# Memory rows of a decoder layer turned on chip in place of a second load, small tensors packed closer, and two more places for weights

## The edit

- **Memory rows.** The input `memN` and its load are gone. `mN` is made from `mT`: 16 turns of 128x128 on PE in four batches of four (`turn_memory`), each batch copied from its PSUM bank to `mN` by ACT (`memory_turned`). Batch 0 stands behind the residual of the own rows, ahead of the turns of `yH`; batch 1 in the first norm behind the shift rows, where one of the two unused matmuls goes; batches 2 and 3 behind the `xq` matmuls, ahead of the turns of `xqH`.
- **Where `mN` lies.** In the ring place of `("upa", 0)`. `HELD` keeps that place out of the rotation until `("ff", 12)`, which SP issues once the mix has read `mN` (`pm_ps`).
- **Packing.** The small tensors of the middle stage (`q_dec`, `zT`, `attn`, `oT`, `hc4`, ...) move together or into the scratch area at `XT`. This frees 8 KB at `AT + 40`, where the tiles' split weights lay, once the last key tile is done.
- **Two more places.** `AT + 40` goes to `("mix", 0)`, issued after `sp.wait_ge(win_ps, N_WIN)`; `GT + 8`, where `mN` was loaded, goes to `("xk", 0)`, issued after the last `z_ps`. The other fresh loads move by one or two in the stream, so that each wait by hand now stands before a later load.
- **xown.** The load of the own rows moves on POOL's queue from the last key tile to the last `z_ps`, since its place is now free only later.
- Some semaphores are merged (`qconv_done` into `conv_done`, `osq_ps` into `sq_ps`, `kc_ps` into `h_ps`); who waits for what stays.

```diff
+MEMORY_ORDER, MEMORY_BANK = ((0, 0), (1, 0), (0, 1), (1, 1)), (1, 4, 1, 6)
-FRESH = {("cmp", 1): 6, ("upb", 0): 7, ("xq", 0): 8, ("xq", 1): 9, ("xq", 2): 10, ("xq", 3): 11, ("xk", 0): 12, ("xk", 1): 13,
-         ("xk", 2): 14, ("xk", 3): 15, ("xv", 0): 16, ("xv", 1): 17, ("ff", 10): 18, ("ff", 11): 19}
+FRESH = {("cmp", 1): 6, ("upb", 0): 7, ("mix", 0): 8, ("xq", 1): 9, ("xq", 2): 10, ("xq", 3): 11, ("xk", 0): 12, ("xk", 1): 13,
+         ("xk", 2): 14, ("xk", 3): 15, ("xv", 0): 16, ("xv", 1): 17, ("xv", 2): 18, ("xv", 3): 19, ("ff", 11): 20}
+HELD = {("ff", 12): ("upa", 0)}
...
+        elif load in HELD:
+            slot.append(slot[PLACE[HELD[load]]])
+            before.append(None)
         else:
+            if STREAM[oldest] in HELD.values():
+                oldest += 1
...
-        SLOT_AT = [RT + 8 * n for n in range(NRING)] + [BT + 8, BT, AT, BT + 16, 9.25, GT + 32, GT + 16, GT + 24, XT + 8, XT + 16,
-                                                        AT + 8, AT + 16, GT, GT + 8]
+        SLOT_AT = [RT + 8 * n for n in range(NRING)] + [BT + 8, BT, AT + 40, AT, BT + 16, 9.25, GT + 8, GT + 32, GT + 16, GT + 24,
+                                                        XT + 8, XT + 16, AT + 8, AT + 16, GT]
+        mN = slots[SLOT[PLACE["upa", 0]]].rearrange("p (m d) -> p m d", m=2)
...
             sp.wait_ge(kq_ps, 1)
-            loads(("upb", 0), ("xq", 0))
+            loads(("upb", 0), ("mix", 0))
+            sp.wait_ge(win_ps, N_WIN)
+            loads(("mix", 0), ("xq", 1))
             sp.wait_ge(z_ps, 2 * H)
-            load(PLACE["xq", 0])
+            load(PLACE["xq", 1])
...
+            sp.wait_ge(z_ps, H * len(LEVELS))
+            load(PLACE["xk", 0])
             sp.wait_ge(own_turned, 3)
             sp.wait_ge(wt_ps, H)
-            load(PLACE["xq", 3])
+            load(PLACE["xk", 1])
             sp.wait_ge(st_ps, R - 1)
-            load(PLACE["xk", 0])
+            load(PLACE["xk", 2])
...
             sp.wait_ge(pm_ps, 4)
-            loads(("ff", 11), ("down", 0))
+            loads(("ff", 12), ("down", 0))
...
             pool.wait_ge(z_ps, H * len(LEVELS))
-            pool.dma_start(mN[:, :, :], memN).then_inc(mem_loaded, 16)
+            pool.dma_start(xown[:, :], x_own).then_inc(xown_loaded, 16)
...
+            def turn_memory(batch, bank):
+                m, half = MEMORY_ORDER[batch]
+                if batch == 0:
+                    pe.wait_ge(mem_loaded, 16)
+                    pe.wait_ge(orn_done, 1)
+                for j in range(4):
+                    last = turn(pb[bank][:, chunk(j)], mT[:, 4 * half + j, chunk(m)], ident)
+                last.then_inc(mt_ps, 1)
...
             residual(7, xown)
+            turn_memory(0, MEMORY_BANK[0])
...
+                if n == 1:
+                    pe.wait_ge(turn_done, 2)
+                    pe.wait_ge(mn_done, 1)
+                    turn_memory(1, MEMORY_BANK[1])
                 if n < 3:
-                    for _ in range(2):
+                    for _ in range(n):
                         mm(pb[bank_pair[0]][:, 0:256], ident, cst[:, 0:256], start=True, stop=True)
...
             halves(2, lambda k: xnT[:, k % 4, k // 4, :], "xq", 4, turned=TURN_N1)
+            for batch in (2, 3):
+                turn_memory(batch, MEMORY_BANK[batch])
...
+                pe.wait_ge(mn_done, (2, 3, 4, 4)[h])
                 half_load(4 + h, lambda k: xqT[:, k % 4, k // 4, :], "xk", h, h, h)
...
-            pe.wait_ge(mem_loaded, 32)
             mem_scores(0)
...
+            def memory_turned(batch):
+                m, half = MEMORY_ORDER[batch]
+                act.wait_ge(mt_ps, batch + 1)
+                act.wait_ge(ring_used, used("upa", 0))
+                act.activation(mN[:, m, 512 * half:512 * half + 512], pb[MEMORY_BANK[batch]], ACT.Copy).then_inc(mn_done, 1)
...
             turned(TURN_Q, xqT, (3, 0))
+            for batch in (2, 3):
+                memory_turned(batch)
```

More of the change, by code:

```diff
@@ L131, in link, with build @@
         self.wait()
-def build(nc, xT, x_own, pos, w_abg, stream, ffn_main, ffn_rest, ffn_down, w2, memT, memN, table, out):
+def build(nc, xT, x_own, pos, w_abg, stream, ffn_main, ffn_rest, ffn_down, w2, memT, table, out):
     ctx = ExitStack()
@@ L215, in build @@
         gB = reg("gB", [P, 512], AT + 30)
-        xown = reg("xown", [P, 512], AT + 32)
+        xown = reg("xown", [P, 512], XT + 6)
         qraw = reg("qraw", [P, 512], XT + 16)
@@ L230, in build @@
[L230 to L236, removed]
+        q_dec = reg("q_dec", [P, H, T], AT + 35)
+        zT = reg("zT", [P, H, T], AT + 36)
+        qnT = reg("qnT", [P, H, T], XT + 25)
+        q_t2 = reg("q_t2", [P, H, T], AT + 38)
+        attn = reg("attn", [P, H, T], AT + 34)
@@ L237, in build @@
+        expq = reg("expq", [P, H, T], XT + 25)
+        oT = reg("oT", [P, H, T], AT + 37)
+        kcmpT = reg("kcmpT", [P, 32], AT + 33.25)
+        kcmp_t = reg("kcmp_t", [P, 32], AT + 33.375)
+        hcmpT = reg("hcmpT", [P, 64], AT + 33.5)
+        hc4 = reg("hc4", [P, P], AT + 32)
+        vcmp = reg("vcmp", [32, HD], AT + 32.5)
+        pc = reg("pc", [P, 2, 32], AT + 33)
+        pcT = reg("pcT", [32, 2 * P], AT + 39)
         w2s = reg("w2s", [P, 2, HD], XT + 24)
-        o_sq = reg("o_sq", [P, H, T], AT + 36)
@@ L239, in build @@
-        obT = reg("obT", [P, H, T], AT + 37)
-        gain_rows = reg("gain_rows", [P, 512], AT + 34)
+        o_sq = reg("o_sq", [P, H, T], AT + 39)
+        obT = reg("obT", [P, H, T], AT + 38)
+        gain_rows = reg("gain_rows", [P, 512], XT + 6)
         yH = reg("yH", [P, 512], AT + 24)
         yT = reg("yT", [P, 4, 2, T], AT + 26)
-        xn = reg("xn", [P, 512], AT + 42)
-        xnT = reg("xnT", [P, 4, 2, T], AT + 44)
-        xqH = reg("xqH", [P, 512], AT + 46)
+        xn = reg("xn", [P, 512], AT + 36)
@@ L247, in build @@
+        xnT = reg("xnT", [P, 4, 2, T], AT + 38)
+        xqH = reg("xqH", [P, 512], XT + 24)
         xqT = reg("xqT", [P, 4, 2, T], BT + 24)
-        hT = reg("hT", [P, JF, 2, T], AT + 36)
+        hT = reg("hT", [P, JF, 2, T], AT + 24)
         mT = reg("mT", [P, KD, ML], GT)
-        mN = reg("mN", [P, 2, D], GT + 8)
         qkH = reg("qkH", [P, XH, 512], XT)
@@ L320, in build @@
             "z_ps", "zi_done", "x_ps", "xi_done", "y_ps", "yi_done", "wt_ps", "wt_done"))
-        v_ps, v_done, st_ps, st_done, o_ps, osq_done, osq_ps, orn_done, oa_done = (sem(k) for k in (
-            "v_ps", "v_done", "st_ps", "st_done", "o_ps", "osq_done", "osq_ps", "orn_done", "oa_done"))
+        v_ps, v_done, st_ps, st_done, o_ps, osq_done, orn_done, oa_done = (sem(k) for k in (
+            "v_ps", "v_done", "st_ps", "st_done", "o_ps", "osq_done", "orn_done", "oa_done"))
         cs_ps, cs_sub, cs_exp, cs_p, ct_ps, ct_done = (sem(k) for k in ("cs_ps", "cs_sub", "cs_exp", "cs_p", "ct_ps", "ct_done"))
@@ L332, in build @@
         pm_ps, pm_done = sem("pm_ps"), sem("pm_done")
+        mt_ps, mn_done = sem("mt_ps"), sem("mn_done")
         ff_silu, ff_done, ht_ps, ht_done = (sem(k) for k in ("ff_silu", "ff_done", "ht_ps", "ht_done"))
@@ L472, in _ @@
             pool.wait_ge(win_ps, N_WIN)
-            pool.dma_start(xown[:, :], x_own).then_inc(xown_loaded, 16)
             pool.wait_ge(a2_done, H)
@@ L792, in _ @@
             mm(pb[6][:, 0:32], w2s[:, 0, :], hcmpT[:, 0:32], start=True, stop=True)
-            mm(pb[6][0:32, 64:192], hcmpT[:, 32:64], w2s[:, 1, :], start=True, stop=True).then_inc(kc_ps, 1)
+            mm(pb[6][0:32, 64:192], hcmpT[:, 32:64], w2s[:, 1, :], start=True, stop=True).then_inc(h_ps, 1)
             for h in range(H):
@@ L892, in _ @@
             pe.wait_ge(osq_done, 2)
-            mm(pb[1][:, 0:H * T], ones, o_sq.rearrange("p h t -> p (h t)"), start=True, stop=True).then_inc(osq_ps, 1)
+            mm(pb[1][:, 0:H * T], ones, o_sq.rearrange("p h t -> p (h t)"), start=True, stop=True).then_inc(sq_ps, 1)
             pe.wait_ge(ob_done, 1)
@@ L976, in _ @@
             turn_px(0)
+            pe.wait_ge(mn_done, 4)
             mix_memory(0, range(4))
@@ L1254, in _ @@
             turned(TURN_N1, xnT, (1, 5))
+            memory_turned(1)
             act.wait_ge(ring_used, used("xq", 3))
@@ L1457, in own_conv @@
                     else:
-                        ins.then_inc(qconv_done, 1)
+                        ins.then_inc(conv_done, 1)
             own_conv()
@@ L1638, in _ @@
             masked(0)
[L1639 removed]
+            dve.wait_ge(h_ps, 2)
             dve.tensor_copy(kcmpT[:, :], pb[6][:, 0:32]).then_inc(kc_done, 1)
@@ L1840 @@
         "memT": np.ascontiguousarray(mem[0].T.reshape(KD, P, ML).transpose(1, 0, 2)),
-        "memN": np.ascontiguousarray(mem[0].reshape(2, P, D).transpose(1, 0, 2)),
     }
```

35 lines of the change are left out of this document (14 added, 21 removed).

## What the kernel has to compute

```python
def memory_cross_attention(x, mem, wq, wk, wv, wo):
    q = (x @ wq).reshape(bn, s, XA_HEADS, XA_HEAD_DIM)        # 4 heads of 256
    k = (mem @ wk).reshape(bn, -1, XA_HEADS, XA_HEAD_DIM)     # mem: 256 x 1024
    v = (mem @ wv).reshape(bn, -1, XA_HEADS, XA_HEAD_DIM)
    p = softmax(einsum('bshd,bmhd->bhsm', q, k) * XA_HEAD_DIM ** -0.5)
    return einsum('bhsm,bmhd->bshd', p, v).reshape(bn, s, D_MODEL) @ wo

y = hybrid_mixer(x, ...)       # gated DeltaNet and sparse attention, gates, output projection
x = layer_norm(DN_ALPHA * x + y, ln1_g, ln1_b)
y = memory_cross_attention(x, mem, wq, wk, wv, wo)
x = layer_norm(DN_ALPHA * x + y, ln2_g, ln2_b)
y = (silu(x @ w_gate) * (x @ w_up)) @ w_down                  # 1024 -> 2816 -> 1024
x = layer_norm(DN_ALPHA * x + y, ln3_g, ln3_b)
```

## Where the time went without the edit

| what | value |
|---|---|
| timed runs | 337.39 us median of 3 (337.28 to 338.25) |
| the profiled execution's own time | 340.73 us |
| its span on the slowest core (core 4) | 339.0 us |
| spans of the eight cores | 326.1 to 339.0 us |
| busy on core 4 | PE 326.9 us (96%), DVE 160.8 (47%), ACT 114.7 (34%), POOL 37.9 (11%) |
| DMA on core 4 | 92.52 MB, mean 273 GB/s |
| chain that ended last on core 4 | PE 81%, DVE 9%, ACT 4%, DMA 3% |

### Its profile

The page is one execution under the profiler, slowest core; times in us unless marked ns, Lnnn a source line. Parts: engine busy times, 40 slices in busy tenths (PEclk is TensorE's granted clock), DMA queues, the critical chain, the costliest instruction groups (busy, mean ns, idle before and its releaser), DMA issues.

```text
span 339.0 us, 4583 instructions; the slowest of 8 cores (326.1 to 339.0 us)
## 1 busy us (share of the span) xinstructions
PE 326.9 (96%) x1887; PEld 197.0 (58%) x1887; DVE 160.8 (47%) x325; ACT 114.7 (34%) x197; POOL 37.9 (11%) x26
## 2 busy tenths in 40 slices
PE   8898999999999999999999999999999999999996
PEld 7666866665775677686888344268735333333333
DVE  1638999996797669787971512001303000002003
ACT  3614537646546830774424011343032000014001
POOL 0002623232114510300000000000000000000000
PEclk9999999999999999999999999999997988888887
DMA  6999860745659368999978999999999999999600
GB/s 110 377 250 347 333 226 25 281 174 189 224 163 310 147 219 308 300 343 341 339 292 267 311 334 337 330 356 342 330 349 340 335 344 333 345 347 335 246 2 31
DMA packets 14069, 92.52 MB, mean 273 GB/s; under 512 B 1568, under 2 KB 2080, under 8 KB 4192
## 3 DMA queue, kind: packets, MB, share of 16 engines
q1 hardware_dynamic: 13680, 89.87, 78.6%
q0 software_dynamic: 368, 2.36, 2.1%
HBM read 91.96 MB, written 0.26 MB: 272 GB/s over the span
## 4 chain that ended last, share of the span: by engine, by line
PE 81%; DVE 9%; ACT 4%; DMA 3%; issue 1%; SPq 0%; DVEq 0%; ACTq 0%
PE banks L536 15%; PE banks L1007 10%; PE banks L1027 7%; PE banks L507 6%; PE banks L509 6%; PE banks L508 6%; PE banks L1012 4%; DMA xraw<-xT 3%; PE banks L959 2%; PE banks L943 2%; PE banks L989 2%; PE banks L574 2%; PE banks L912 2%; PE banks L748 1%; PE banks L849 1%
## 5 line engine op out<-in xcount | busy, mean ns | idle before, releaser
L507 PE MATMUL banks<-xh,wlo 128*128 128x512 f32 x112 | 45.1, 402 | 2.3 <-ACT pads L1058 1.1
L509 PE MATMUL banks<-xh,whi 128*128 128x512 f32 x112 | 43.7, 390 | 0.0
L508 PE MATMUL banks<-xl,whi 128*128 128x512 f32 x112 | 43.6, 390 | 0.0
L458 POOL TENSOR_TENSOR wlo<-slot,whi 128x1024 fp32r<-128x1024 f32 x11 | 28.4, 2586 | 68.8 <-ACT whi L1049 68.8
L1007 PE MATMUL banks<-slot,xnT 128*64 128x512 f32 x128 | 34.0, 681 | 0.0
L507 PEld LDWEIGHTS banks<-xh,wlo 128*128 128x128 f32 x112 | 21.0, 188 | 8.9 <-issue 2.5
L1710 DVE BATCH_NORM_STATS2 small<-banks 128x6 f32<-128x512 f32 x3 | 2.1, 699 | 47.5 <-PE banks L1027 25.0
L1349 DVE SCALAR_TENSOR_TENSOR kvT<-pads,cst,kvT 128x512 f32<-128x512 f32 x24 | 24.0, 1000 | 0.9
L1750 DVE TENSOR_TENSOR hH<-silu_t,banks 128x512 f32<-128x512 f32 (+1 forms) x3 | 1.8, 640 | 46.2 <-PE banks L1007 45.3
L509 PEld LDWEIGHTS banks<-xh,whi 128*128 128x128 f32 x112 | 21.0, 188 | 4.5
L508 PEld LDWEIGHTS banks<-xl,whi 128*128 128x128 f32 x112 | 21.1, 188 | 4.3 <-issue 0.2
(11 more groups left out here) (332 smaller groups left out, 517.7 us busy)
## 6 DMA issues: line engine op xcount, KB each, us to landing
slot<-stream SPq DMA_DIRECT2D x48, 1024.0 KB, 12.9
slot<-ffn_main SPq DMA_DIRECT2D x16, 1024.0 KB, 20.2
slot<-ffn_down SPq DMA_DIRECT2D x11, 1024.0 KB, 26.8
slot<-ffn_rest SPq DMA_DIRECT2D x8, 768.0 KB, 19.3
slot<-stream SPq DMA_DIRECT2D x2, 512.0 KB, 7.5
xraw<-xT SPq DMA_DIRECT2D x2, 512.0 KB, 10.0
mT<-memT POOLq DMA_DIRECT2D x1, 1024.0 KB, 11.8
mN<-memN POOLq DMA_DIRECT2D x1, 1024.0 KB, 11.9
```

The costliest lines, as they stand in the source:

```text
L458: pool.tensor_tensor(wlo[:, n % 2, :], slots[at][:, (n % 2) * KD * P:(n % 2 + 1) * KD * P], whi[:, n % 2, :].bitcast(F32), ALU.subtract).t ...
L507: mm(ps, lo[:, c], xh[:, k, :], start=k == 0, stop=False)
L508: mm(ps, hi[:, c], xl[:, k, :], start=False, stop=False)
L509: last = mm(ps, hi[:, c], xh[:, k, :], start=False, stop=k == KD - 1)
```

## Measured

The kernel now needs 0.96% less time.

The changed kernel takes 334.06 us (median of 4 runs, 333.89 to 334.54); the kernel before took 337.49 (4 runs, 337.28 to 338.25) beside it. The ratio is 0.9904, with a 95% interval of 0.9878 to 0.993: 3.4 us faster. The forecast was 334.9.

What follows compares the result with a forecast made beforehand. Two close bounds: last weight landing at full clock, PE itself at 0.81. Landing 3.1 + 2.5 = 5.6 us earlier; of it core 3's 2.92 - 0.40, taken as 2.5, off 337.4 gives 334.9 us; range for 8 in 10: 331.6 to 338.8.

Steps and rivals of the forecast that it cites:

- the likeliest case: End of the kernel: the last weight landing sets the end; 331.6 to 336.3 us, chance 0.44.
- Bytes, 3.1 us: DMA queue: dropping the 1024 KB `mN` load frees all 16 engines for 3.1 us, so later loads land earlier.
- The rival that only the 3.1 us of `mN` count: DMA queue stops elsewhere, say at the held place; only 3.1 us count, time 334.9; no separate chance given.
- Places, 2.5 us: DMA at 178 to 182 us: two more places fill core 3's nearly idle stretch, 2.5 us, ends 0 and 2.5.
- only lengthens the queue, which was full there: DMA queue: claim that the early place for `("mix", 0)` adds queue length only; no size given.
- The sum, 5.6 us of landing: Last weight landing: 3.1 + 2.5 = 5.6 us earlier on every core.
- What PE gets of it: `down` matmuls: PE gains only its waits, 2.92 us on core 3, 2.7 on core 0, nothing on 4, 5, 7.
- No wait on any core: `down` matmuls: sign of being right, PE waits for `down` weights on no core.
- Turns, 0.40 us: Behind the `xq` matmuls: batches 2 and 3 take 0.88 us, a gap hides 0.48, 0.40 goes on every core's path.
- Copies: ACT, four copies of 128x512 at about 0.60 us: cost 0; uncovered, `xk` matmuls wait up to 0.6 us.
- The clock rival: Late part: timed runs end on cores at clock 0.81 without weight waits, so no gain, 337.8 us; chance 0.34.
- The colder clock: First norm, from about 204 us: clock falls to 0.50 on a spared slowest core, 1.5 us, 339.3 us; chance 0.18.

Runs made afterwards that it cites:

- the kernel with turns only: Changed kernel's memory-row turns put into the kernel before, load places and order unchanged, against the kernel before: 333.8 us, ratio 0.9989.
- the split table: Constant table loaded in two parts, VectorE's rotary columns first; ratios to the kernel before: added to the changed kernel 329.6 us, 0.9819; to the kernel before 333.6 us, 0.9962.
- before again: The kernel before run once more with nothing edited, against the kernel before: ratio 1.0013.
- after again: The whole change run once more beside its two halves, against the kernel before: ratio 0.9896.
- the second chip: Kernel before 344.95 us; changed kernel with only place `GT + 8` 341.9, only `AT + 40` 342.6, eight turns more 343.4, batch 3 behind the `xqH` turns 342.2.

## Review

### Why the prediction was right, and where not

- *The time.* 334.06 against 334.9, and 334.06 lies in the likeliest case's own range. The way to it was partly another.
- *Bytes, 3.1 us.* The size holds in the sum, but not alone: the queue then runs dry sooner, and 2.5 of the 3.1 us are lost again. The rival that only the 3.1 us of `mN` count was priced at the full 2.5 us too; the kernel with turns only gained 0.4 us, which is not told from nothing.
- *Places, 2.5 us.* The size was right, with some luck: it came from one core of one execution, and single cores show 1.5 to 3.9 us, but the means are 2.9, 2.6 and 2.6 in the three profiles of kernels with the hole of before. A step that failed is that the place for `("mix", 0)` "only lengthens the queue, which was full there": it closes as much of the hole as the other one. A load asked for sooner into a full queue moves every later wait of SP one load further down the list, to the hole.
- *The sum, 5.6 us of landing.* On the mean of the cores 2.1 in the first pair of profiles (3.1 without the held-up cores), 7.5 in the second and 5.2 in the pair with the split table; the sum lies among them. The kernel after alone has mean landings of 319.1, 315.1 and 316.6 us in its three profiles. From one pair of executions such a term is known to some 2 to 3 us.
- *What PE gets of it.* The mechanism holds: in before again all eight cores waited, in after again none. "No wait on any core" missed in the first profile after (0.5 to 2.3 us on three cores). The figure of 2.5 us was from core 3 of before, which I took for a plain core at full clock. It was the held-up one, by 20.9 us where the other seven have 18.0 or 18.1. So that 2.5 us lies near the 3.4 measured is in part luck: it was the wait of a core that was late for another reason. I looked at its end alone, and this is the row at its start that I didn't read:

```profile
66.69 0.47 PE L590 MATMUL banks<-sq_l,ones_r 128*128 128x512 f32 x1 [2.60 <-issue]
```

The view names no releaser here, but VectorE's `sq_l` runs from 63.75 to 66.48 us, 2.73 instead of 0.69, beside a split of GpSimd at 63.22, as on core 0 of after.

What the prediction left unknown, which kind of core sets the time of the runs, has its answer there: a core that is late from the start, with its last landing as late as it is. Of the 11 profiles without the split 9 end on a held-up core; 22 of their 88 cores are held up, and none of the 24 with the split.

- *Turns, 0.40 us.* On core 3 the turns of `xqH` start 0.86 us behind the `xq` matmuls where it was 0.48 in the earlier trace rows: 0.38 later. At the `xk` matmuls 0.32 are left. Batches 0 and 1 cost nothing to be seen: the turns of `yH` still wait for VectorE, 0.18 us. *Copies*: no `xk` matmul waits for one in any profile.
- *The clock rival.* None of the 72 cores in the other nine profiles outside the second chip shows 0.81, so cores 4 and 5 of before were a chance of that execution. On the second chip all cores have it. There no core of the four profiles waits for `down`, as the rival said, and still all four variants are 1.5 to 3 us below before. Why is open: before has no profile there, and the median of its mean clocks, 0.956, is a little lower than the 0.959 to 0.961 of the four. The rule of the prediction (the Trainium skill, TensorE: Matmul & The Clock Gate, The HAM clock gate: the limiter sets a whole die to 13/16) agrees with the traces in size and not in scope. Where it acts, it acts on two cores at a time. On core 4 and on core 5 of before it began at 268 us; in one profile of the second chip cores 0 and 1 have three stretches of 15.1 us from 244, 274 and 294 us, cores 2 and 3 have four, the first from 190, and cores 4 and 5, and 6 and 7, have shorter ones of their own.
- *The colder clock.* In the first norm the clock falls to 0.50 between 202 and 211 us on 46 of 80 cores in the profiles with turns (58%) and on 17 of 32 in those without (53%). The rival's push is not there: one unused matmul less and four turns more make no difference that 112 cores show. The rule cited for it (the Trainium skill, TensorE: Matmul & The Clock Gate, PE-mode transpose: turns don't count as busy in the same way) is not tested alone by these cores, as a matmul went where the turns came.

### What to carry to other kernels

When the DMA queue runs dry once, a load removed ahead of that point is little gain until the hole is closed: look for the hole first, on all cores, and count bytes behind it. A place that comes free long before the hole helps it as much as one right at it, each by one load's time. And before the slowest core's end is explained, look at its first 70 us: if it lags the others from there, the wait at its end is not all there is to take.

### What the runs showed of the hardware

- One late transfer of 971 KB in the first 25 us costs a core 2.5 to 6.2 us. On core 0 of after PE waited 2.8 us, and then came 6.8 us at a granted clock of 0.50; core 3 of before waited 2.6 us and stayed at 1.00.
- The cost of a late table comes as a step. On the 22 held-up cores the table landed 28.7 to 30.26 us before `window_tile(6)` starts on PE, on the other 66 30.28 us or more. And on all 22 one `sq_l` takes 2.7 to 2.9 us beside a split of GpSimd, on the others 0.69. So a transfer that is a little too late lets two engines meet, and costs 2.5 us at the least.
- Which core is late changes from execution to execution. The table landed at 21.2 to 25.8 us on the cores of before and at 21.7 to 27.1 on those of after, with the same loads ahead of it.
- A VectorE operation of 0.43 us takes 2.5 us where GpSimd splits a weight beside it. The long `rope_t` steps at 27.68 and 33.92 us in the chain of core 0 above lie beside these two rows of GpSimd's timeline, and end 0.3 us behind them:

```profile
27.65 2.39 POOL L471 TENSOR_TENSOR wlo<-slot,whi 128x1024 fp32r<-128x1024 f32 x1 [9.37 <-ACT whi L1079]
33.58 2.57 POOL L471 TENSOR_TENSOR wlo<-slot,whi 128x1024 fp32r<-128x1024 f32 x1 [3.54 <-ACT whi L1079]
```

- Near 258 us, in the second norm, the clock falls to 0.50 on 11 of 32 cores without turns and on 6 of 48 with them (the second chip left out). I didn't look for the reason; each fall costs an estimated 1.7 us (3.4 us at half clock), so a part of the gain may lie there.
- The mean DMA rate behind 182 us is 335 GB/s in one execution and 339 in another. Over 128 us that 1% is 1.5 us of landing, as much as a term of the forecast.
